# Scaling the values of a gated DeltaNet on VectorE instead of ScalarE

## The diff under test

The scaling of the transposed values by the factor per token (`vsc`) is done by one `tensor_tensor` of VectorE over 128x512 with the four factor columns broadcast (`bcol`), instead of four `activation` calls of ScalarE over 128x128. The planner has the step on VectorE with a cost of 0.598 us (0.68 us until its result is there) in place of 1.0 and 1.13 us. The semaphore counts follow. As the planner sees other costs, it may put steps of any engine in this stage in another order.

```diff
--- before.py
+++ after.py
@@ -192,7 +192,7 @@
             "nw": (0.478, 0.6), "y": (0.158, 0.28), "sq": (0.477, 0.6), "ln": (0.57, 0.69), "rs": (0.52, 0.63), "h": (0.477, 0.6), "z": (0.478, 0.6),
             "T6": (0.264, 0.37), "P": (0.264, 0.395), "lnk": (0.24, 0.27), "ta": (0.478, 0.6), "tb": (0.478, 0.6)},
     "dve": {"t1": (1.196, 1.28), "t2": (1.196, 1.28), "t3": (1.196, 1.28), "S": (0.258, 0.344), "Sb": (0.258, 0.344), "c": (0.6, 0.686), "b": (0.6, 0.686),
-            "at": (0.6, 0.68), "u": (0.6, 0.68), "kg": (0.598, 0.68), "kd": (0.598, 0.68), "t": (0.66, 0.743), "D0": (0.333, 0.436), "D": (0.33, 0.42),
+            "at": (0.6, 0.68), "u": (0.6, 0.68), "kg": (0.598, 0.68), "vs": (0.598, 0.68), "kd": (0.598, 0.68), "t": (0.66, 0.743), "D0": (0.333, 0.436), "D": (0.33, 0.42),
             "T": (0.33, 0.42), "sa": (0.62, 0.7), "ma": (0.6, 0.69), "mb": (0.6, 0.69)},
     "pool": {"t0": (1.07, 1.12), "init": (1.11, 1.23), "qg": (1.034, 1.084), "xo": (1.215, 1.264), "m": (1.031, 1.083), "add": (1.215, 1.265)},
 }
@@ -395,7 +395,7 @@
             yield st("dve", k("kg"), 0.7, k("trk"), *old)
             yield st("dve", k("kd"), 0.7, k("trk"), ("conv", u, "kdf"), *old)
             yield st("pe", k("trv"), 0.22, ("conv", u, "silu", 2), *last)
-            yield st("act", k("vs"), 1.52, k("trv"), ("conv", u, "vsc"), *old)
+            yield st("dve", k("vs"), 0.7, k("trv"), ("conv", u, "vsc"), *old)
             yield st("pe", k("ex"), 0.22, k("vs"))
             yield st("act", k("eg"), 0.6, k("ex"), *([("prep", G - 2, "qg")] if G >= 2 else []), table="exp")
             yield st("pe", k("mk"), 0.22, k("eg"))
@@ -972,8 +972,8 @@
         t_za0, t_xb0 = [arena_t[:, zp_off + i * 2048:zp_off + (i + 1) * 2048].bitcast(BF16).rearrange("p (k n) -> p k n", k=8) for i in range(2)]
 
         p_p = [count(f"p_p{s}", "trk trv ex mk kk kq pl0 dd0 " + " ".join(f"pl{l} dd{l}" for l in range(1, 7)) + " w") for s in range(2)]
-        a_p_ = [count(f"a_p{s}", "vs eg e " + " ".join(f"P{l}" for l in range(7)) + " T6 nw") for s in range(2)]
-        d_p = [count(f"d_p{s}", "kg kd u at " + " ".join(f"D{l} T{l}" for l in range(6))) for s in range(2)]
+        a_p_ = [count(f"a_p{s}", "eg e " + " ".join(f"P{l}" for l in range(7)) + " T6 nw") for s in range(2)]
+        d_p = [count(f"d_p{s}", "kg kd vs u at " + " ".join(f"D{l} T{l}" for l in range(6))) for s in range(2)]
         g_p = [count(f"g_p{s}", "iD iT qg") for s in range(2)]
 
         p_s = count("p_s", "vn upd o"); a_s = count("a_s", "y"); d_s = count("d_s", "Sb S")
@@ -1568,7 +1568,7 @@
                                 ins = pe.transpose(out=z["Xb"][:, sl], in_=vT[:, sl], identity=identb[:])
                             P.up(ins, n, name)
                         elif name == "ex":
-                            pe.wait_ge(A.sem, A.at(n, "vs"))
+                            pe.wait_ge(V.sem, V.at(n, "vs"))
                             P.up(pe.matmul(out=X[:, :], lhsT=sel24[:, h * 128:(h + 1) * 128], rhs=gcr[:, g0:g0 + GW], start=True, stop=True), n, name)
                         elif name == "mk":
                             pe.wait_ge(A.sem, A.at(n, "eg"))
@@ -1821,16 +1821,7 @@
                         s, n, r, h, u, g = i % 2, i // 2, i % 3, i // NG, i // 2, i % 2
                         z, R, q = ZP[s], ZR[r], hsc[u % 3]
                         X, Y, P, A, V = z["X"], z["Y"], p_p[s], a_p_[s], d_p[s]
-                        if name == "vs":
-                            act.wait_ge(a_k.sem, a_k.at(u, "vsc"))
-                            if i >= 3:
-                                act.wait_ge(p_s.sem, p_s.at((i - 3) * GC + GC - 1, "o"))
-                            act.wait_ge(P.sem, P.at(n, "trv"))
-                            for cc, sl in enumerate(SL):
-                                c = g * GC + cc
-                                ins = act.activation(out=R["Vs"][:, sl], in_=z["Xb"][:, sl], func=AF.Copy, scale=q["vsc"][:, c:c + 1])
-                            A.up(ins, n, "vs")
-                        elif name == "eg":
+                        if name == "eg":
                             act.wait_ge(P.sem, P.at(n, "ex"))
                             if n:
                                 act.wait_ge(g_p[s].sem, g_p[s].at(n - 1, "qg"))
@@ -1972,6 +1963,12 @@
                                 dve.wait_ge(p_s.sem, p_s.at((i - 3) * GC + GC - 1, "upd"))
                             dve.wait_ge(a_k.sem, a_k.at(u, "kdf"))
                             V.up(dve.tensor_tensor(out=by4(R["Kd"]), in0=by4(z["Yb"][:, 0:GW]), in1=bcol(q["kdf"][:, g * GC:(g + 1) * GC]), op=ALU.mult), n, "kd")
+                        elif name == "vs":
+                            dve.wait_ge(a_k.sem, a_k.at(u, "vsc"))
+                            if i >= 3:
+                                dve.wait_ge(p_s.sem, p_s.at((i - 3) * GC + GC - 1, "o"))
+                            dve.wait_ge(P.sem, P.at(n, "trv"))
+                            V.up(dve.tensor_tensor(out=by4(R["Vs"]), in0=by4(z["Xb"][:, 0:GW]), in1=bcol(q["vsc"][:, g * GC:(g + 1) * GC]), op=ALU.mult), n, "vs")
                         elif name == "u":
                             dve.wait_ge(P.sem, P.at(n, "kk"))
                             dve.wait_ge(A.sem, A.at(n, "e"))
```

## The computation

```python
def gated_delta_chunked(q, k, v, beta, g, s0):      # chunks of the prompt, per head
    ...
    gc = jnp.cumsum(g, axis=-1)
    decay = jnp.exp(jnp.where(causal, gc[..., :, None] - gc[..., None, :], -jnp.inf))
    kb = k * beta[..., None]
    a_mat = jnp.where(strict, jnp.einsum('bhncd,bhnsd->bhncs', kb, k) * decay, 0.0)
    a_mat = a_mat + jnp.eye(C, dtype=jnp.float32)
    rhs = jnp.concatenate([v * beta[..., None], kb * jnp.exp(gc)[..., None]], axis=-1)
    sol = lax.linalg.triangular_solve(a_mat, rhs, left_side=True, lower=True, unit_diagonal=True)
    u, w = sol[..., :dv], sol[..., dv:]
    ...
    def step(S, xs):
        u_c, w_c, qd_c, aqk_c, kd_c, gl_c = xs
        v_new = u_c - jnp.einsum('bhcd,bhde->bhce', w_c, S)
        o = jnp.einsum('bhcd,bhde->bhce', qd_c, S) + jnp.einsum('bhcs,bhse->bhce', aqk_c, v_new)
        S = S * gl_c[..., None, None] + jnp.einsum('bhcd,bhce->bhde', kd_c, v_new)
        return S, o

def mixer_layer(...):
    h = rmsnorm(x, norm_pre) * (1.0 + scale[:, None]) + shift[:, None]
    proj = h @ w_in
    hA, cA, bA, zA, qkv, zB, beta_raw, alpha_raw, gA, gB = jnp.split(proj, offs, axis=-1)
    a_conv, new_buf_a = causal_dwconv(cA * hA, buf_a, conv_a_w)
    yA = ((bA * a_conv) * jax.nn.silu(zA)) @ w_out_a
    qkv_c, new_buf_b = causal_dwconv(qkv, buf_b, conv_b_w)
    qkv_c = jax.nn.silu(qkv_c)
    q, k, v = jnp.split(qkv_c, [D_K, 2 * D_K], axis=-1)
    ...
    o, S = gated_delta_chunked(q, k, v, beta, g, s0)
    o = rmsnorm(o, onorm_w) * jax.nn.silu(zB.reshape(bsz, L, N_HEADS, HEAD_V).astype(jnp.float32))
    yB = o.reshape(bsz, L, D_V).astype(x.dtype) @ w_out_b
    merged = jax.nn.sigmoid(gA) * yA + jax.nn.sigmoid(gB) * yB
    post = rmsnorm(merged @ w_o, norm_post)
    y = (x + gate[:, None] * post).astype(x.dtype)
    return y, new_buf_a, new_buf_b, S
```

## Baseline

| | before |
|---|---|
| time, median of 3 runs | 1256.92 us (1254.63 to 1264.57) |
| profiled execution, its own time | 1256.36 us |
| its span (slowest core, core 4) | 1254.8 us |
| spans of the 8 cores | 1241.1 to 1254.8 us |
| TensorE busy | 1105.3 us (88%) |
| VectorE busy | 759.9 us (61%) |
| ScalarE busy | 711.2 us (57%), of it 137.3 us in 107 table loads |
| GpSimd busy | 455.0 us (36%) |
| chain that ended last | TensorE 71% of the span, issue 6%, VectorE 5%, ScalarE 4% |

### One profiled run, no edit

How to read it: one execution, slowest core, us unless ns; L and a number is a source line. 1 busy time by engine, 2 the same in 40 slices (tenths; PEclk the granted TensorE clock), 3 DMA queues, 4 the chain that set the end, 5 groups by cost and what they waited for, 6 DMA issues and landing times.

```text
span 1254.8 us, 29228 instructions; the slowest of 8 cores (1241.1 to 1254.8 us)
## 1 busy us (share of the span) xinstructions
PE 1105.3 (88%) x9104; PEld 613.5 (49%) x9104; DVE 759.9 (61%) x1374; ACT 711.2 (57%) x1535; POOL 455.0 (36%) x738
## 2 busy tenths in 40 slices
PE   1364899999999999999999999898899879999996
PEld 1361344555555555555656555555454534444442
DVE  0462348888998899787888857867631313323335
ACT  1550146878788778776686748574732423333333
POOL 1211333434456345564546345434343201111110
PEclk9877899999999999999999979897999979999999
DMA  9974230420433213308235405121571172131113
GB/s 164 310 113 74 70 59 9 69 52 17 77 52 67 43 33 61 65 13 164 48 92 102 106 14 125 30 78 51 163 249 43 49 246 82 38 134 68 68 68 135
DMA packets 60678, 109.84 MB, mean 88 GB/s; under 512 B 14265, under 2 KB 40505, under 8 KB 56626
## 3 DMA queue, kind: packets, MB, share of 16 engines
q0 software_dynamic: 10896, 44.45, 19.4%
q1 hardware_dynamic: 49634, 63.52, 16.1%
HBM read 115.27 MB, written 37.60 MB: 122 GB/s over the span
## 4 chain that ended last, share of the span: by engine, by line
PE 71%; issue 6%; DVE 5%; ACT 4%; DMA 2%; POOL 2%; DVEq 0%; ACTq 0%; POOLq 0%; SPq 0%
PE ps_B L1548 17%; PE ps_B L1486 15%; PE ps_B L1671 13%; PE ps_B L1467 4%; PE ps_B L1692 4%; PE ps_B L1529 3%; PE ps_B L1595 2%; PE ps_B L1605 2%; PE ps_B L1602 1%; DMA sb_arena<-xbs_scratch 1%; PE ps_B L1512 1%; ACT L63 1%; DVE sb_arena L1933 1%; PE ps_B L1621 1%; PE ps_B L1628 1%
## 5 line engine op out<-in xcount | busy, mean ns | idle before, releaser
L1548 PE MATMUL ps_B<-sb_hT,sb_arena 128*128 128x512 bf16 x1024 | 274.7, 395 | 26.0 <-DMA sb_arena<-w_bra 13.1
L1486 PE MATMUL ps_B<-sb_hT,sb_wt 128*128 128x512 bf16 x1024 | 268.2, 385 | 2.9 <-DVE sb_arena L1940 1.7
L1933 DVE SCALAR_TENSOR_TENSOR sb_arena<-sb_arena,sb_vecs 128x1024 f32<-128x1024 f32 x144 | 200.9, 1401 | 4.8 <-POOL sb_arena L1292 3.3
L63 ACT ACT_TABLE_LOAD x107 | 137.3, 1283 | 33.4 <-PE ps_B L1548 9.5
L1548 PEld LDWEIGHTS ps_B<-sb_hT,sb_arena 128*128 128x128 bf16 x1024 | 91.0, 100 | 123.1 <-issue 53.7
L1486 PEld LDWEIGHTS ps_B<-sb_hT,sb_wt 128*128 128x128 bf16 x1024 | 89.1, 98 | 84.9 <-issue 13.4
L1852 ACT ACTIVATE sb_arena<-ps_B 128x256 bf16<-128x256 f32 x224 | 86.6, 397 | 53.1 <-PE ps_B L1595 52.2
L1225 POOL TENSOR_TENSOR sb_hT<-sb_arena 128x512 bf16<-128x512 f32 x24 | 30.4, 1267 | 190.9 <-DVE sb_arena L2026 190.9
L1671 PE MATMUL ps_B<-sb_hT,sb_arena 128*128 128x512 bf16 (+1 forms) x512 | 96.4, 332 | 1.9 <-POOL sb_XBs L1374 1.9
L1991 DVE CAST_PREDICATED sb_arena<-sb_mkb,ps_B 128x256 bf16<-128x256 uint16 x160 | 68.8, 432 | 41.7 <-PE ps_B L1605 40.3
L2005 DVE SCALAR_TENSOR_TENSOR sb_arena<-sb_arena,sb_egl,ps_B 128x128 bf16<-128x128 f32 x240 | 74.1, 342 | 28.3 <-PE ps_B L1628 23.8
(11 more groups left out here) (270 smaller groups left out, 2231.2 us busy)
## 6 DMA issues: line engine op xcount, KB each, us to landing
sb_arena<-xp SPq DMA_DIRECT2D x32, 512.0 KB, 11.8
sb_wt<-w_head POOLq DMA_DIRECT2D x8, 1024.0 KB, 11.7
sb_arena<-w_bra POOLq DMA_DIRECT2D x32, 256.0 KB, 4.7
S_s<-sb_arena SPq DMA_DIRECT2D x8, 1024.0 KB, 5.1
y_p<-sb_arena SPq DMA_DIRECT2D x16, 512.0 KB, 2.9
sb_arena<-ada_w POOLq DMA_DIRECT2D x6, 1024.0 KB, 14.4
za_scratch<-sb_arena SPq DMA_DIRECT2D x32, 128.0 KB, 2.5
gate_weights_bf<-w_gate POOLq DMA_DIRECT2D x8, 512.0 KB, 9.8
```

Source lines behind the costliest of these rows:

```text
L63: self.act.preload_act_table_set(self.SETS[name])
L1486: ins = pe.matmul(out=B[0][:, :], lhsT=wt[:, k, j * 128:(j + 1) * 128], rhs=hT[:, k, t0:t0 + 512], start=(k == 0), stop=(k == 7))
L1548: ins = pe.matmul(out=B[1][:, :], lhsT=wA[:, j, k, :], rhs=hT[:, k, t0:t0 + 512], start=(k == 0), stop=(k == 7))
L1933: d_c[j].up(dve.scalar_tensor_tensor(out=acc, in0=pres[j][:, t:t + HW], scalar=vecs[:, V_CB + t * 24 + ch:V_CB + t * 24 + ch + 1], in1=acc ...
```

## On the chip

Change in run time: +1.6%.

| | before | after |
|---|---|---|
| time, median | 1258.13 us (1254.63 to 1264.57, 4 runs) | 1279.47 us (1277.62 to 1281.25, 4 runs) |
| ratio to before | | 1.0164, 95% interval 1.0119 to 1.0208 |
| spans of the 8 cores | 1241.1 to 1254.8 us | 1259.1 to 1279.7 us |
| granted clock of the cores | 0.947 to 0.957 | 0.934 to 0.950 |
| TensorE busy, slowest core | 1105.3 us | 1123.2 us |

The kernel became 1.6% slower, about 21 us. ScalarE has less work and VectorE more, as the change says, but the largest new entry is TensorE: it runs the same 9104 matmuls and is busy 17.9 us longer. These are the busy tenths after, by fortieth of the span.

What follows compares the result with a forecast made beforehand. The prediction took TensorE to bound the stage of heads. A gain of about 2 to 4 us and a loss of about 2 to 5 us cancel, giving 1258 us, no change, with a range from 1243 to 1275.

Steps and rivals of the forecast that it cites:

- TensorE bounds the stage of heads: Stage of heads, about 200 to 900 us: TensorE busy 97.25 and 94.86 of 100 us, above VectorE and ScalarE.
- The moved work: Scaling of values, 32 groups: 47.5 us leave ScalarE (1.48 us each), 21.9 us join VectorE (683 ns each).
- The direct gain: Stage of heads: a step shorter by about 0.8 us and ScalarE's relief trim TensorE's waits, about 2 to 4 us.
- the direct loss: Stage of heads: added VectorE work lengthens TensorE's waits for VectorE, 3.8 us in the largest row, by about 2 to 5 us.
- VectorE would fill up to 91 or 92%: Two middle stretches: VectorE gains about 3 us of work per 100 us, from 88 or 89.
- The warning: Late stretch: conv chain and mask copies fall behind, TensorE starves and its clock drops, about 1275 us; slower by over 1%: 0.23.
- The failed step: Whole order planned anew: waits and clock dips shift either way, most spread from the late stretch, 12 us idle TensorE per 100.

## Afterwards

### Why the prediction was wrong

The forecast was 1258 us (1243 to 1275), no change, and 1279.47 us was measured. The main cause of the loss is the new order of instructions, not the moved instruction: a planner in the kernel, a greedy simulation over estimated costs, fixes the order of all engines from 120 to 1000 us (the stage of heads), and it made another order from the new costs. With the instruction moved to VectorE and the old order kept, the kernel took 1257.26 us, against 1257.05 us for the kernel before beside it (ratio 1.0010). With the instruction left on ScalarE and the new order taken, it took 1288.86 us (1.0263).

- **TensorE bounds the stage of heads: right.** It is busy for over 90% of most stretches. The loss appears as TensorE time: idle, or busy at the lower clock. The tail behind the stage took the same 226 us.
- **The moved work: right for VectorE, mis-sized for ScalarE.** The new instruction was put at 683 ns and took 681 (687 in the old order). The forecast removed 47.5 us from ScalarE by multiplying 371 ns with 128 activations, but successive activations overlap: the row's busy time is 31.9 us for 28 groups, 1.14 us a group, or 36.5 us in all. So the step got shorter by some 0.5 us, not 0.8. This had no part in the miss.
- **The direct gain (2 to 4 us) and the direct loss (2 to 5 us) are small and cancel: right for the slowest core in the old order, with the loss put too low.** Moving the instruction alone changed the time by 0.1%, inside its interval. But in that kernel TensorE's waits for VectorE grew by 7.4 us and those for ScalarE fell by 2.0, and the mean span of the eight cores grew by 4.4 us. In the new order the same move is a gain of about 1%: 1.0164 with VectorE against 1.0263 with ScalarE, where TensorE waits 10.2 us longer for ScalarE. A likely reading, from one pair of kernels each, is that an order planned around a step of 0.68 us pays for a step of 1.1 us, while one planned around the long step does not use a short one.
- **VectorE would fill up to 91 or 92% in the middle stretches: near in the old order, wrong in the new one.** From 300 to 400 and from 400 to 500 us it was busy for 87.90 and 89.22 of 100 us before, for 89.95 and 90.11 with the instruction moved and the old order kept, and for 86.37 and 80.16 after the change. The warning that VectorE would starve TensorE late in the stage, at 1275 us, came near in time by luck. About half of the delay does arise late, but not by VectorE: from 700 to 1040 us TensorE's waits for it fell from 12.2 to 7.7 us. What grew most there is the wait for the load of the gate weights, 1.2 us before, 5.5 us after, and 0.8 us with the instruction moved and the old order kept.
- **The failed step: the new order was taken as a spread of some 15 us around zero.** It was a term of its own, +22 us with the new instruction and +32 us with the old one, and larger than everything that was summed. The kernel before with one planner cost changed from 1.0 to 1.05 us, the same work on the same engines, took 1277.64 us (1.0170). The kernel after with its cost changed from 0.598 to 0.568 us took 1246.13 us (0.9927). So the same instructions of the change give 1279 or 1246 us, by their order. The range was too narrow for that. That its centre was wrong too is explained, but not shown, by the planner's own arithmetic: there the stage before ends at 801.3 us, and for 21 costs of the step from 0.9 to 1.1 us the ends lie between 799.6 and 815.0, with a median of 807.0. The order after ends at 815.0 us, late among its own 21 neighbours (costs from 0.498 to 0.698 us, ends from 803.5 to 821.2, median 810.0). By these figures the order before was a good draw and the one after a bad one; only four orders were measured.
- **What of the order costs.** Of 21.9 us in the mean span of the cores, 12.0 are, by an estimate from busy time and granted clock, time that TensorE lost to the clock, 5.9 are added idle time, and 3.8 neither. On core 4 the clock from 800 to 900 us was 0.78 after against 0.88 before, and its longest dip, at 0.50 from 870 to 890 us, comes behind 10 us in which TensorE was busy for 7.23. By the Trainium skill, "TensorE: Matmul & The Clock Gate", Part 1, "the default state is throttled, and activity releases the throttle"; this dip agrees, as it follows the thin stretch and ends while TensorE is kept busy. Another dip, on core 4 of the kernel before, has no such stretch right ahead of it: TensorE was busy for 9.87 of the 10 us from 720 to 730 us, and the clock was 0.76 and then 0.50 in the next two windows. Table loads do not explain the loss: the kernels of 1279 and 1246 us both have 119 of them, against 107 before.

Still open is which steps of the new order make its thin stretches and delay the gate weights. Of TensorE's 1721 planned steps, 1585 stand at another place, and no run took this apart. It is also open whether the change, averaged over many orders, is a gain: one pair of kernels in one order says about 0 for the slowest core and a loss of 4 us for the mean, one in another says about 1%, and the planner's median ends (807.0 and 810.0 us) say a small loss.

### What to carry to other kernels

Where a planner fixes the order from costs, a change of a step is two changes, and they have to be measured apart: keep the old order with the new instruction, and the new order with the old one. Before a local change is judged, move a cost by a few per cent in the kernel as it stands; here that alone, with a cost whose order ends late in the planner's arithmetic, was worth 1.7%, and the change in an order that ends early was 0.7% faster than before instead of 1.6% slower. The planner's own end time (801.3, 803.5, 813.0 and 815.0 us for kernels of 1257, 1246, 1278 and 1279 us) separated the two good orders from the two bad ones and did not rank the two good ones, whose work also differs. And look at the mean of the cores beside the slowest one: the moved instruction in the old order cost 0.2 us by the slowest core and 4.4 us by the mean.

### What was not expected of the hardware

The granted clock took more of the loss (12.0 us, as estimated above) than idle time did (5.9 us). From 120 to 1000 us TensorE is busy for over 90% of most stretches, and still it lost 28 us to the clock there before the change and 37 us after, in the mean of the cores. The same kind of matmul shows both levels of the clock in one row. Of these 192, in the tail of core 4 before, the median took 380 ns, at the level of 2.4 GHz, and the longest 634 ns (the granted clock there was 0.50 from 1010 to 1020 us and 1.00 from 1100 to 1200 us):

```profile
L1671 PE MATMUL ps_B<-sb_arena,sb_wt x192: 379/380/634, 1017.7 to 1222.8; 128*128 128x512 bf16 x192
```

A low busy share ahead of a dip is not the whole of it. These are windows of 10 us of core 4 before the change:

```profile
710.00:720.00 10.00, 9.13 (x82) 5.71 (x82) 8.78 (x14) 6.94 (x18) 5.59 (x14) 1.00 0.65 120
720.00:730.00 10.00, 9.87 (x93) 5.54 (x91) 6.26 (x11) 6.11 (x15) 8.37 (x7) 1.00 0.05 16
730.00:740.00 10.00, 9.64 (x106) 6.63 (x105) 6.93 (x14) 6.50 (x13) 6.82 (x16) 0.76 0.09 29
740.00:750.00 10.00, 10.00 (x51) 5.49 (x50) 4.44 (x9) 2.02 (x5) 1.54 (x4) 0.50 0.00 1
```

The clock fell to 0.76 and then 0.50 with TensorE busy for 9.87 of the 10 us ahead of it. Core 7, with the same instructions, was at 1.00 in every window of 10 us between 570 and 780 us. So dips do not stand at the same places on every core, and the spans of the cores in one execution differ by 13.7 us before and 20.6 us after the change (1241.1 to 1254.8 and 1259.1 to 1279.7 us). What made a dip come on one core and not on another was not tried.
